# Attention's mask added behind the scores, over its nonzero blocks alone, and attention's first loads issued a stage earlier

## The chip, the cores and the metric

The kernel runs on one core of a Trainium2 chip. The metric is device time in microseconds (us) of the whole program. Engines are named as in the profile: PE (TensorE, matmuls), PEld (its weight loads), DVE (VectorE), ACT (ScalarE), POOL (GpSimd), SP (SyncE, which issues most DMAs). Every tile here is 128 partitions high.

## The reference, cut to what matters

Two layers on 1024 tokens of width 1024; layer 0 mixes tokens by windowed attention, layer 1 by a Fourier transform, and a mixture of 64 experts follows each. The change is in layer 0's attention: 16 heads of 64, 4 key heads, blocks of 128 queries.

```
for block b:                                    # 128 queries, 3 key tiles of 128 around them
    s_near = q_b @ k_window.T * 64**-0.5        # 384 keys (256 at both ends of the sequence)
    s_near = where(|query - key| <= 128, s_near, -inf)
    s_far  = q_b @ k_ctx.T * 64**-0.5           # 256 context keys, no mask
    p = softmax([s_near, s_far, sink_h])        # the sink only enters the sum
    o_b = p_near @ v_window + p_far @ v_ctx
```

## The kernel before, in words

The program is a row of stages; between two stages all engines meet at a barrier. `project_qkv` (lines 302 to 659) normalises and modulates the tokens, projects q, k and v, rotates q and k, transposes them, and beside that sums the layers' modulation rows on DVE from weights that SP streams in. Transposed q goes to DRAM, one tile of 128 queries at a time (`q_dram`, L428); `modc` is a 128 x 2048 buffer in which the last of those sums are made and from which they are written out (L395). SP leaves the stage when all these writes have landed (the waits at its end, under L374 in the trace).

`attend` (lines 662 to 938) then loads the mask, q tiles 0 and 1 and the sink logits (L721 to L724), and works in 64 steps p: 8 query tiles, and for each 8 pairs of heads. The two heads of a pair lie on partitions 0 to 63 and 64 to 127, so each score matmul uses 64 rows of the array. One step on PE is, in this order: `turn(p)` (L897: transposes of the probabilities, 10 blocks of 128, or 8 in the first and last query tile), every fourth step `denominators` (L925), `values` (L917, outputs of 64 rows, alternately 3 and 2 key blocks), and `scores(p + 2)`. `scores` first writes the mask into PSUM by a bf16 identity matmul (L873, over all near keys, though the mask's middle block is zero), adds the near scores to it (L875), and computes the context scores (L880, or L883, L884 and L886). Its last matmul waits on `near_mm`, the near scores' end, since two row halves of the array must not write one PSUM bank together. `score_mm` then releases DVE.

DVE takes the row maxima (`top`, L767 and L772), ACT the exponentials (L826), PE transposes them, and DVE and ACT copy the transposes out of PSUM (L780, L834). The scores of p + 2 lie in the same PSUM buffer as the transposes of p, so `scores(p + 2)` waits for both copies (`copied_d`, `copied_a`). Edge steps are those of the first and last query tile (p 0 to 7 and 56 to 63; 256 near keys), middle steps the other 48.

Of the kernel before, what the change touches and what calls it, by code (L numbers as in the profile page):

```python
# [14 lines left out]
BF16 = mybir.dt.bfloat16  # L15
# [7 lines left out]
P = 128  # L23
D = 1024
SEQ = 1024
CTX = 256
KT = D // P
NT = SEQ // P
# [174 lines left out]
def trunk(nc, A, out):  # L203
# [9 lines left out]
    with ExitStack() as whole:  # L213
# [35 lines left out]
        scatter_sems = [sem(f"added_l{l}") for l in range(DEPTH)]  # L249
        early_sum_in, early_ln_in = sem("early_sum_in"), sem("early_ln_in")  # L250

        def fetch_early(sp, layer):
# [48 lines left out]

        def project_qkv(kT, v):

# [7 lines left out]
            with ExitStack() as ctx:  # L311
                sb, ps, sem = pools(ctx)
                modc = sb("modc", [P, 2 * D])
                w_q, w_kv = sb("w_q", [P, KT, QW]), sb("w_kv", [P, KT, 2 * KVW])
# [39 lines left out]
                T_done, qT_done, kT_done = sem("qkT_mm"), sem("qT_done"), sem("kT_done")  # L354
                q_out = sem("q_out")
                w_ada = [A["w_ada"][l].rearrange("(p k) n -> p k n", k=KT) for l in range(DEPTH)]
# [17 lines left out]
                with nc.Block(no_gpsimd_drain=True) as block:  # L374
                    @block.sync
                    def _(sp):
# [29 lines left out]
                        def load_x(i):  # L406
                            sp.dma_start(x[:, 2 * i:2 * i + 2], A["x"][0][2 * i * P:(2 * i + 2) * P].rearrange("(t p) d -> p t d", p=P)).then_inc(x_in[i], 16)
# [5 lines left out]
                        for i in range(1, NT // 2):  # L413
                            load_x(i)
                        sp.wait_ge(cleared, 1)
# [245 lines left out]

        def attend(kT, v, w_o, oT):

# [5 lines left out]
            with ExitStack() as ctx:  # L669
                sb, ps, sem = pools(ctx)  # L670
                qT = sb("qT_in", [P, 2, KT, P])
                mask = sb("mask", [P, 3, P], BF16)
                identb = sb("identb", [P, P], BF16)
                sink, nsink = sb("sink", [P, H]), sb("nsink", [P, H])
                mx, nm = sb("mx", [P, 2, 2]), sb("nm", [P, H])
# [7 lines left out]
                psO, psR = ps("att_o", [P, 4, P]), ps("att_den", [P, 4, P])  # L683
                c_in, mask_in, set_up, own = sem("att_in"), sem("mask_in"), sem("att_set_up"), sem("att_own")
                q_in = [sem(f"q_in{i}") for i in range(2)]
                w_in, zeroed, zero_out = sem("w_o_in"), sem("zero_rows_done"), sem("zero_rows_out")
                near_mm, score_mm, max_done, exp_done = sem("near_mm"), sem("score_mm"), sem("max_done"), sem("exp_done")
                T_first, T_rest, copied_a, copied_d, pv_mm, o_done = (sem(n) for n in (
# [28 lines left out]
                with nc.Block(no_gpsimd_drain=True) as block:  # L717
                    @block.sync
                    def _(sp):
                        def load(t):  # L720
                            sp.dma_start(qT[:, t % 2].rearrange("p k c -> p (k c)"), q_dram[t]).then_inc(q_in[t % 2], 16)  # L721
                        sp.dma_start(mask[:].rearrange("p t s -> p (t s)").bitcast(mybir.dt.uint16), A["mask"]).then_inc(mask_in, 16)
                        load(0)
                        sp.dma_start(sink[:], A["attn_sinks"][0:1].to_broadcast([P, H])).then_inc(c_in, 16)  # L724
                        load(1)
                        for a in range(2):
# [29 lines left out]
                    def _(dve):  # L756
                        dve.tensor_copy(identb[:], ident[:]).then_inc(set_up, 1)
                        dve.wait_ge(c_in, 16)
                        dve.tensor_scalar(nsink[:], sink[:], -1.0, None, ALU.mult).then_inc(set_up, 1)
# [97 lines left out]
                    def _(pe):  # L857
                        pe.wait_ge(set_up, 1)
                        pe.wait_ge(mask_in, 16)

                        def scores(p):
                            t, h = heads(p)
                            kv, k = h // 4, h // 2
                            if p % PAIRS == 0:
                                pe.wait_ge(q_in[t % 2], t // 2 * 16 + 16)
                            at_least(pe, copied_a, p - 1)
# [4 lines left out]
                            far = [kT[j * HD:(j + 1) * HD, kv, (NT + 2) * P:(NT + 2) * P + CTX] for j in range(2)]  # L871
                            for j in range(2):
                                pe.matmul(sc[j][:, 0:W], identb[:], mask[:, slot(t, 0) - t:slot(t, 0) - t + len(tiles)], start=True, stop=False)  # L873
# [9 lines left out]
                            pe.matmul(sc[0][:, W:W + P], q[0], far[0][:, 0:P], start=True, stop=True)  # L883
                            pe.matmul(sc[1][:, W:S], q[1], far[1], start=True, stop=True)  # L884
                            pe.wait_ge(near_mm, p + 1)
                            last = pe.matmul(sc[0][:, W + P:S], q[0], far[0][:, P:CTX], start=True, stop=True)  # L886
                            last.then_inc(score_mm, 1)
# [1388 lines left out]
        with ExitStack() as ctx:  # L2276
            sb, _, _ = pools(ctx)
            kT = sb("kT", [P, KV_HEADS, KSLOTS * P])
            v = sb("v", [P, KSLOTS, KVW])
            project_qkv(kT, v)  # L2280
            w_o = beside(right, "w_o", [P, KT, D])
            oT = beside(right, "oT", [P, KT, SEQ])
            attend(kT, v, w_o, oT)
        moe(0, oT, w_o, logits, right)
# [27 lines left out]
```

## Time and profile before

| | us |
|---|---|
| median of 3 runs (2989.58 to 2992.18) | 2991.39 |
| the profiled execution's own time | 2985.72 |
| its span | 2983.9 |
| PE busy in the span | 2821.2 (95%) |
| DVE busy | 1748.6 (59%) |
| ACT busy | 502.8 (17%) |

The span runs from the first to the last instruction of the profiled execution. A busy PE is not PE at its peak: matmuls overlap, and a row's length holds the drain of its last matmul, so the distance between the starts of two rows is the better measure.
### The profile page before, as it was taken

The page shows a single profiled execution, that of the slowest core. Times are in us where ns is not written, and L with a number is a line of the kernel's source. Part 1 is how long each engine was busy: PE and PEld are TensorE (multiplying, and loading weights), DVE is VectorE, ACT ScalarE, POOL GpSimd, SP SyncE. Part 2 cuts the span into 40 slices and gives each one's busy share as a digit, 9 for nine tenths or more (in the row PEclk, how much of TensorE's full clock was granted, in tenths as well). Part 3 has the DMA queues.
Part 4 walks back from the last instruction along what each step waited for, and adds up shares of the span by engine and source line. Part 5 has one row for each costly group of instructions (what it writes and reads, how often), then busy time and mean ns, then how long its engine had stood idle before and what let it go on. Part 6 is the DMA issues. An engine that isn't in the chain of part 4 may idle for free. (4 is left out here: it accounts for less than half of the span.)

```text
span 2983.9 us, 40641 instructions
## 1 busy us (share of the span) xinstructions
PE 2821.2 (95%) x15188; PEld 1361.0 (46%) x15191; DVE 1748.6 (59%) x3359; ACT 502.8 (17%) x1060; POOL 531.8 (18%) x404
## 2 busy tenths in 40 slices
PE   8998999999899999999999698998999999999995
PEld 3444666454444444444444274543444444444442
DVE  4994555566656555555555545664565555555555
ACT  1113555201111111111111240011110111111113
POOL 0000000110022222222222211101222222222222
PEclk9998999999999999999999899998999999999998
DMA  9786200201599999999999622017989999998996
GB/s 365 255 276 205 80 15 8 76 29 50 222 331 333 312 304 317 314 352 328 349 308 310 216 91 83 29 50 290 306 287 329 291 372 316 321 350 272 309 337 198
DMA packets 147085, 715.00 MB, mean 240 GB/s; under 512 B 16702, under 2 KB 22078, under 8 KB 94665
## 3 DMA queue, kind: packets, MB, share of 16 engines
q1 hardware_dynamic: 104252, 556.14, 48.6%
q0 software_dynamic: 42336, 154.16, 20.9%
q8 instruction: 123, 2.02, 0.3%
q10 hardware_dynamic: 304, 2.11, 0.2%
q14 instruction: 70, 0.57, 0.1%
HBM read 597.50 MB, written 114.84 MB: 239 GB/s over the span
## 5 line engine op out<-in xcount | busy, mean ns | idle before, releaser
L1696 PE MATMUL exG<-ring,xT 128*32 128x512 f32 (+2 forms) x2352 | 683.6, 596 | 5.2 <-DMA ring<-in_exp_w_up_dram 3.5
L1507 DVE COPY xT<-exX 128x512 f32<-128x512 f32 x146 | 100.9, 691 | 683.3 <-PE exX L1684 683.0
L1696 PEld LDWEIGHTS exG<-ring,xT 128*32 128x32 f32 (+2 forms) x2352 | 240.2, 141 | 347.9 <-issue 343.5
L1730 PE MATMUL exD<-ring,ex_hT 128*32 128x512 f32 (+2 forms) x1176 | 356.1, 606 | 1.7 <-DVE w_fnet L1545 0.8
L1640 ACT ACTIVATE ex_hT<-exH 128x256 f32<-128x256 f32 x144 | 55.2, 383 | 1458.1 <-PE exH L1718 1458.1
L1513 DVE RECIPROCAL ex_e<-ex_e 128x256 f32<-128x256 f32 x142 | 248.9, 1753 | 4.9
L1696 PE MATMUL exG<-oT,xT 128*32 128x512 f32 (+2 forms) x592 | 193.1, 598 | 1.2 <-DVE xT L1507 1.2
L1454 POOL DMA_INDIRECT y_scratch<-w_fnet,idx_out x72 | 136.6, 1897 | 305.6 <-DMA y_scratch<-w_fnet,idx_out 165.3
L1454 POOL DMA_INDIRECT y_scratch<-w_o,idx_out x72 | 132.1, 1834 | 307.6 <-DMA y_scratch<-w_o,idx_out 171.7
L1477 DVE TENSOR_TENSOR mod<-place,slots 128x1024 bf16<-128x1024 f32 (+3 forms) x196 | 174.0, 911 | 5.3 <-PEq L234 4.7
L1696 PE MATMUL exG<-w_fnet,xT 128*32 128x512 f32 (+2 forms) x608 | 172.4, 599 | 4.8 <-DMA ring<-in_exp_w_up_dram 4.8
L1730 PEld LDWEIGHTS exD<-ring,ex_hT 128*32 128x32 f32 (+2 forms) x1176 | 116.3, 142 | 127.8 <-issue 126.9
L767 DVE TENSOR_REDUCE mx<-pair 128x2 f32<-128x1280 f32 (+1 forms) x64 | 91.2, 1425 | 126.4 <-PE pair L886 95.0
L1696 PE MATMUL exG<-w_o,xT 128*32 128x512 f32 (+2 forms) x464 | 148.2, 593 | 0.7 <-DVE xT L1507 0.7
L286 POOL TENSOR_TENSOR rstd<-var,halves 128x1 f32<-128x1 f32 x42 | 63.0, 1501 | 466.6 <-DVE var L272 466.6
L1443 POOL DMA_INDIRECT fT<-u_scratch,idx x72 | 71.2, 989 | 376.0 <-DVEq L1502 370.6
L1443 POOL DMA_INDIRECT oT<-u_scratch,idx x72 | 71.2, 988 | 367.3 <-DVEq L1502 351.9
L1696 PE MATMUL exG<-fT,xT 128*32 128x512 f32 (+2 forms) x432 | 122.5, 600 | 0.9 <-DVE xT L1507 0.9
L1251 PE MATMUL mixY<-w_fnet,fT 128*128 128x512 f32 x256 | 113.8, 603 | 6.1 <-PEq L234 4.7
L1251 PE MATMUL mixY<-w_o,oT 128*128 128x512 f32 x256 | 111.7, 594 | 3.2 <-PEq L234 1.8
L1272 PE MATMUL mixG<-sh_gate_up,u2T 128*128 128x512 f32 x256 | 112.6, 593 | 0.0
L636 PE MATMUL psQ<-w_q,uT 128*128 128x512 f32 x256 | 111.2, 592 | 0.0
(416 smaller groups left out, 4294.9 us busy)
## 6 DMA issues: line engine op xcount, KB each, us to landing
ring<-in_exp_w_gate_dram SPq DMA_DIRECT2D x64, 1024.0 KB, 10.1
ring<-in_exp_w_up_dram SPq DMA_DIRECT2D x64, 1024.0 KB, 14.3
ring<-in_exp_w_down_dram SPq DMA_DIRECT2D x64, 1024.0 KB
ada_w<-in_w_ada_dram SPq DMA_DIRECT2D x48, 512.0 KB, 5.5
oT<-in_exp_w_gate_dram SPq DMA_DIRECT2D x17, 1024.0 KB
oT<-in_exp_w_up_dram SPq DMA_DIRECT2D x17, 1024.0 KB
oT<-in_exp_w_down_dram SPq DMA_DIRECT2D x17, 1024.0 KB, 7.2
fT<-in_exp_w_gate_dram SPq DMA_DIRECT2D x17, 1024.0 KB
```

What stands on the lines that cost most here:

```text
L286: pool.tensor_tensor(r["rstd"][:], r["var"][:], halves[:], ALU.pow).then_inc(r["ready"], 1)
L636: last = pe.matmul(psQ[:, c], uT[:, k], cols, start=k == 0, stop=k == KT - 1)
L767: dve.tensor_reduce(mx[:, p % 2], pair[p % 2][:, 0:2 * width(p)[1]].rearrange("p (a s) -> p a s", a=2), AX, ALU.max).then_inc(own, 1)
L1251: last = pe.matmul(psY[:, c], src[:, k, t * P:(t + 1) * P], w[:, k, c * 512:(c + 1) * 512], start=k == 0, stop=k == KT - 1)
L1272: last = pe.matmul(psG[:], uT[:, t % DEEP, k], wgu[:, k], start=k == 0, stop=k == KT - 1)
L1443: pool.indirect_dma_start(out=xg[:, par], out_offset=None, in_=u_dram, in_offset=bass.IndirectOffsetOnAxis(ap=idx[:, par:par + 1], axis=0) ...
L1454: pool.indirect_dma_start(out=y_dram[layer], out_offset=bass.IndirectOffsetOnAxis(ap=idx_out[:, par:par + 1], axis=0), in_=yo[:, par], in_ ...
L1477: last = dve.tensor_tensor(hot[:, par, :, at:at + n], place[:, :, r:r + 1].to_broadcast([P, NT, n]), slots[:, start:start + n].unsqueeze(1 ...
L1507: dve.tensor_copy(xT[:, par, 0:KT // 2], psX[:, 0:KT // 2]).then_inc(xT_d, 1)
L1513: link(dve.reciprocal(e[:], e[:]))
L1696: last = pe.matmul(psG[par][p:p + m], xT[:, par, k, p:p + m], ring[s % RING][:, 0:2, k * FF:(k + 1) * FF], start=k == 0, stop=k == KT - 1)
L1730: last = pe.matmul(psD[p:p + m, c], hT[:, k * P + p:k * P + p + m], ring[s % RING][:, 2, k * D + c * 512:k * D + (c + 1) * 512], start=k = ...
```

## The change

Scores: far scores first, then near, then the mask, added by the same identity matmul over only the blocks that are not the query's own (the first and third of three, by a stride; one of two at the sequence's ends). In middle steps the near scores wait on `far_mm`, the end of the first far matmul. Loads: the q buffer becomes `modc` itself (`first_q`), mask and sink move out of `attend`; SP issues mask and sink in the projections ahead of the row sums' weights, and q tiles 0 and 1 before the last q tile is written. The projections end when those four loads have landed, and `attend`'s SP waits for the q writes.

```
@@ project_qkv, SP
                         for i in range(1, NT // 2):
                             load_x(i)
+                        sp.dma_start(mask[:]..., A["mask"]).then_inc(first_in, 16)
+                        sp.dma_start(sink[:], A["attn_sinks"][0:1].to_broadcast([P, HEADS])).then_inc(first_in, 16)
                         sp.wait_ge(cleared, 1)
...
+                            if s == N + 1:
+                                sp.wait_ge(acc_out, 48)
+                                for t in range(2):
+                                    sp.wait_ge(q_out, 16 * (t + 1))
+                                    sp.dma_start(modc[:, t * D:(t + 1) * D], q_dram[t]).then_inc(first_in, 16)
                             if s >= CT + 2:
                                 t = s - CT - 2
                                 sp.wait_ge(qT_done, t + 1)
                                 sp.dma_start(q_dram[t], qT[:].rearrange("p k c -> p (k c)")).then_inc(q_out, 16)
-                        sp.wait_ge(q_out, 16 * NT)
-                        sp.wait_ge(acc_out, 48)
+                        sp.wait_ge(first_in, 64)
@@ attend, SP
-                        (mask, load(0), sink, load(1))
+                        sp.wait_ge(q_out, 16 * NT)
@@ attend, scores(p)
-                            for j in range(2):
-                                pe.matmul(sc[j][:, 0:W], identb[:], mask[...], start=True, stop=False)
-                            for j in range(2):
-                                last = pe.matmul(sc[j][:, 0:W], q[j], near[j], start=False, stop=True)
-                            last.then_inc(near_mm, 1)
                             if len(tiles) < 3:
-                                pe.wait_ge(near_mm, p + 1)
                                 for j in range(2):
                                     last = pe.matmul(sc[j][:, W:S], q[j], far[j], start=True, stop=True)
-                                last.then_inc(score_mm, 1)
-                                return
-                            (far: sc[0] first 128, sc[1] 256, wait near_mm, sc[0] last 128)
+                                last.then_inc(far_mm, 1)
+                                for j in range(2):
+                                    pe.matmul(sc[j][:, 0:W], q[j], near[j], start=True, stop=False)
+                            else:
+                                pe.matmul(sc[0][:, W + P:S], q[0], far[0][:, P:CTX], start=True, stop=True).then_inc(far_mm, 1)
+                                pe.matmul(sc[1][:, W:S], q[1], far[1], start=True, stop=True)
+                                pe.matmul(sc[0][:, W:W + P], q[0], far[0][:, 0:P], start=True, stop=True)
+                                pe.wait_ge(far_mm, p + 1)
+                                for j in (1, 0):
+                                    pe.matmul(sc[j][:, 0:W], q[j], near[j], start=True, stop=False)
+                            edge = [i for i, k in enumerate(tiles) if k != t]
+                            for j in range(2):
+                                over = sc[j][:, 0:W].rearrange("p (s c) -> p s c", c=P)[:, edge[0]:edge[-1] + 1:2]
+                                last = pe.matmul(over, identb[:], mask[...:2], start=False, stop=True)
                             last.then_inc(score_mm, 1)
```

On PE, a middle step's scores between `values` and the next `turn` stood like this before (each semaphore stands under the name of the one that had its number first: early_in3 and early_in2 are the two copies, x_in0 is near_mm, x_in3 the exponentials):

```order
L917 MATMUL att_o<-pT,v 64x256 x2
L873 MATMUL pair_5<-mask,identb 128x384 [waits early_in3_3,early_in2_3]
L873 MATMUL pair_5<-mask,identb 128x384
L875 MATMUL pair_5<-kT,qT_in 128x384 x2
L883 MATMUL pair_5<-kT,qT_in 128x128
L884 MATMUL pair_5<-kT,qT_in 128x256
L886 MATMUL pair_5<-kT,qT_in 128x128 [waits x_in0_3]
L897 MATMUL pair_5<-ident,prob 128x128 [waits x_in3_3]
```

The mask's two rows stand first, and the wait on near_mm stands on the last score row. This is the same place now (w_kv_in is far_mm, early_in1 and early_in0 the copies, x_in1 the exponentials):

```order
L919 MATMUL att_o<-pT,v 64x256 x2
L879 MATMUL pair_5<-kT,first_q 128x128 [waits early_in1_3,early_in0_3]
L880 MATMUL pair_5<-kT,first_q 128x256
L881 MATMUL pair_5<-kT,first_q 128x128
L884 MATMUL pair_5<-kT,first_q 128x384 [waits w_kv_in_3]
L884 MATMUL pair_5<-kT,first_q 128x384
L888 MATMUL pair_5<-mask,identb 128x2x128 x2
L899 MATMUL pair_5<-ident,prob 128x128 [waits x_in1_3]
```

The mask moved from the front to the end, and each of its two matmuls went from 384 columns to two blocks of 128. At an edge step L873 (128x256, twice), L875 and L880 became L874 (far), L877 (near) and L888 (128x128, twice), and the wait between near and far is gone.

On SP, the projections' end and attention's start were these rows before (q_out and acc_out are the waits on the writes):

```order
L428 DMA qT_scratch<-qT 128x1024 [waits qT_done_3]
L395 DMA acc_scratch<-modc 128x2048 [waits acc_done_3]
L428 DMA qT_scratch<-qT 128x1024 [waits qT_done_3] x2
L374 UNCONDITIONAL_BRANCH [waits acc_out_3,q_out_3]
L718 UNCONDITIONAL_BRANCH [waits barrier_Pool_Activation_PE_DVE_SP_release]
L722 DMA mask<-in_mask_dram 128x384
L721 DMA qT_in<-qT_scratch 128x1024
L724 DMA sink<-in_attn_sinks_dram 128x16
L721 DMA qT_in<-qT_scratch 128x1024
L729 DMA w_o<-in_attn_w_o_dram 64x4x1024 x4
```

All four small loads stand behind the barrier (L718). Now the rows there are these:

```order
L395 DMA acc_scratch<-first_q 128x2048 [waits acc_done_3]
L435 DMA qT_scratch<-qT 128x1024 [waits qT_done_3]
L431 DMA first_q<-qT_scratch 128x1024 [waits q_out_1,acc_out_3]
L431 DMA first_q<-qT_scratch 128x1024 [waits q_out_1]
L435 DMA qT_scratch<-qT 128x1024 [waits qT_done_3]
L374 UNCONDITIONAL_BRANCH [waits attention_in_3]
L723 UNCONDITIONAL_BRANCH [waits barrier_Pool_Activation_PE_DVE_SP_release]
L731 DMA w_o<-in_attn_w_o_dram 64x4x1024 [waits q_out_1]
```

The two q loads stand ahead of the last q write, and the wait on all q writes stands behind the barrier, ahead of the load of `w_o`.

## Rows read from the trace of the kernel before

**Rows 1.** Waits of SP, 38 to 254 us (total, times, longest).

```profile
SPq L374 <- DMA qT_scratch<-qT: 2.2, 1, 2.2
```

**Rows 2.** Timeline of SP, ACT, DVE, PE around the stage boundary (start, length, instruction).

```profile
243.73 7.50 SPq L428 DMA_DIRECT2D qT_scratch<-qT  x2
...
251.58 1.02 ACT L558 ACTIVATE mod<-psT 128x1024 f32<-128x1024 f32 x1 [0.70 <-PE psT L616]
...
254.80 0.56 DVE L757 CAST identb<-ident 128x128 bf16<-128x128 f32 x1 [4.24 <-PEq L234]
...
258.57 0.59 PE L873 MATMUL pair<-mask,identb 128*128 128x256 bf16 x2 [7.03 <-DMA qT_in<-qT_scratch]
```

**Rows 3.** Stretches: PE, PEld, DVE, ACT, POOL busy us, PE's clock, DMA.

```profile
254.80:258.50 3.70, 0.00 (x0) 0.00 (x0) 0.56 (x1) 0.00 (x0) 0.48 (x1) 0.50 0.53 169
...
258.50:272.00 13.50, 12.53 (x46) 6.57 (x46) 5.24 (x9) 3.38 (x9) 0.00 (x0) 0.51 0.98 204
```

**Rows 4.** Timeline of PE, four middle steps.

```profile
357.61 0.50 PE L873 MATMUL pair<-mask,identb 128*128 128x384 bf16 x2
...
361.98 0.48 PE L873 MATMUL pair<-mask,identb 128*128 128x384 bf16 x2 [0.23 <-DVE pT L780]
...
366.49 0.50 PE L873 MATMUL pair<-mask,identb 128*128 128x384 bf16 x2
366.92 0.92 PE L875 MATMUL pair<-kT,qT_in 64*128 64x384 f32 x4
...
368.31 1.31 PE L897 MATMUL pair<-ident,prob 128*128 128x128 f32 x10
369.56 1.08 PE L917 MATMUL att_o<-pT,v 128*64 128x256 f32 x8
370.86 0.48 PE L873 MATMUL pair<-mask,identb 128*128 128x384 bf16 x2 [0.22 <-DVE pT L780]
...
375.81 0.50 PE L873 MATMUL pair<-mask,identb 128*128 128x384 bf16 x2
```

**Rows 5.** Timeline of DVE, the same steps.

```profile
368.42 1.49 DVE L767 TENSOR_REDUCE mx<-pair 128x2 f32<-128x1280 f32 x1 [2.15 <-PE pair L886]
...
370.02 0.69 DVE L780 COPY pT<-pair 128x512 f32<-128x512 f32 x1
```

**Rows 6.** Timeline of DVE and PE in the projections, after the first weights for the sums.

```profile
59.33 0.68 DVE L505 TENSOR_SCALAR mod<-mod 1x1024 f32<-1x1024 f32 x1 [5.78 <-DMA ada_w<-in_w_ada_dram]
...
74.09 1.28 DVE L281 SCALAR_TENSOR_TENSOR u<-u,rstd,mod 128x1024 f32<-128x1024 f32 x1 [0.52 <-POOL rstd L286]
...
79.44 1.04 PE L643 MATMUL psT<-ident,u 128*128 128x128 f32 x8
```

**Rows 7.** Timeline of PE, transposes in the projections, and bf16 before fp32 later on.

```profile
103.17 1.04 PE L654 MATMUL psqT<-ident,t 128*128 128x128 f32 x8
104.04 0.60 PE L656 MATMUL pskT<-ident,kr 128*128 128x128 f32 x4
...
760.27 0.38 PE L1324 MATMUL mixY<-r_cumb,onesb 128*128 128x512 bf16 x1
760.49 0.59 PE L1289 MATMUL mixD<-sh_down,sh_hT 128*128 128x512 f32 x1
```

**Rows 8.** Timeline of PE, edge steps of the last query tile.

```profile
520.71 0.39 PE L873 MATMUL pair<-mask,identb 128*128 128x256 bf16 x2
521.03 0.70 PE L875 MATMUL pair<-kT,qT_in 64*128 64x256 f32 x4
521.80 0.70 PE L880 MATMUL pair<-kT,qT_in 64*128 64x256 f32 x4
522.44 1.09 PE L897 MATMUL pair<-ident,prob 128*128 128x128 f32 x8
...
524.73 0.38 PE L873 MATMUL pair<-mask,identb 128*128 128x256 bf16 x2 [0.18 <-DVE pT L780]
...
537.55 0.39 PE L873 MATMUL pair<-mask,identb 128*128 128x256 bf16 x2
```

More of the change, by code:

```diff
@@ L250, in trunk @@
         early_sum_in, early_ln_in = sem("early_sum_in"), sem("early_ln_in")
+        q_out = sem("q_out")
         def fetch_early(sp, layer):
@@ L299, in post_norm, with project_qkv @@
             return normalise(dve, link, r, z, out, LN_EPS, n, lnp[:, 0], lnp[:, 1])
-        def project_qkv(kT, v):
+        def project_qkv(kT, v, modc, mask, sink):
             QUAD = 4
@@ L312, in project_qkv @@
                 sb, ps, sem = pools(ctx)
-                modc = sb("modc", [P, 2 * D])
                 w_q, w_kv = sb("w_q", [P, KT, QW]), sb("w_kv", [P, KT, 2 * KVW])
@@ L354, in project_qkv @@
                 T_done, qT_done, kT_done = sem("qkT_mm"), sem("qT_done"), sem("kT_done")
-                q_out = sem("q_out")
+                first_in = sem("attention_in")
                 w_ada = [A["w_ada"][l].rearrange("(p k) n -> p k n", k=KT) for l in range(DEPTH)]
@@ L414, in _ @@
                             load_x(i)
+                        sp.dma_start(mask[:].rearrange("p t s -> p (t s)").bitcast(mybir.dt.uint16), A["mask"]).then_inc(first_in, 16)
+                        sp.dma_start(sink[:], A["attn_sinks"][0:1].to_broadcast([P, HEADS])).then_inc(first_in, 16)
                         sp.wait_ge(cleared, 1)
@@ L659, in _, with attend @@
                                 whole_rows(2 * (s - N) + 1)
-        def attend(kT, v, w_o, oT):
+        def attend(kT, v, w_o, oT, first_q, mask, sink):
             W = 3 * P
@@ L670, in attend @@
                 sb, ps, sem = pools(ctx)
-                qT = sb("qT_in", [P, 2, KT, P])
-                mask = sb("mask", [P, 3, P], BF16)
+                qT = first_q[:].rearrange("p (i k c) -> p i k c", i=2, k=KT)
                 identb = sb("identb", [P, P], BF16)
-                sink, nsink = sb("sink", [P, H]), sb("nsink", [P, H])
+                nsink = sb("nsink", [P, H])
                 mx, nm = sb("mx", [P, 2, 2]), sb("nm", [P, H])
@@ L683, in attend @@
                 psO, psR = ps("att_o", [P, 4, P]), ps("att_den", [P, 4, P])
-                c_in, mask_in, set_up, own = sem("att_in"), sem("mask_in"), sem("att_set_up"), sem("att_own")
+                set_up, own = sem("att_set_up"), sem("att_own")
                 q_in = [sem(f"q_in{i}") for i in range(2)]
                 w_in, zeroed, zero_out = sem("w_o_in"), sem("zero_rows_done"), sem("zero_rows_out")
-                near_mm, score_mm, max_done, exp_done = sem("near_mm"), sem("score_mm"), sem("max_done"), sem("exp_done")
+                far_mm, score_mm, max_done, exp_done = sem("far_mm"), sem("score_mm"), sem("max_done"), sem("exp_done")
                 T_first, T_rest, copied_a, copied_d, pv_mm, o_done = (sem(n) for n in (
@@ L721, in load @@
                             sp.dma_start(qT[:, t % 2].rearrange("p k c -> p (k c)"), q_dram[t]).then_inc(q_in[t % 2], 16)
[L722 to L725, printed above, removed]
+                        sp.wait_ge(q_out, 16 * NT)
                         for a in range(2):
@@ L757, in _ @@
                         dve.tensor_copy(identb[:], ident[:]).then_inc(set_up, 1)
-                        dve.wait_ge(c_in, 16)
                         dve.tensor_scalar(nsink[:], sink[:], -1.0, None, ALU.mult).then_inc(set_up, 1)
@@ L858, in _ @@
                         pe.wait_ge(set_up, 1)
-                        pe.wait_ge(mask_in, 16)
                         def scores(p):
@@ L864, in scores @@
                             if p % PAIRS == 0:
-                                pe.wait_ge(q_in[t % 2], t // 2 * 16 + 16)
+                                at_least(pe, q_in[t % 2], t // 2 * 16)
                             at_least(pe, copied_a, p - 1)
@@ L871, in scores @@
                             far = [kT[j * HD:(j + 1) * HD, kv, (NT + 2) * P:(NT + 2) * P + CTX] for j in range(2)]
-                            for j in range(2):
-                                pe.matmul(sc[j][:, 0:W], identb[:], mask[:, slot(t, 0) - t:slot(t, 0) - t + len(tiles)], start=True, stop=False)
-                            for j in range(2):
-                                last = pe.matmul(sc[j][:, 0:W], q[j], near[j], start=False, stop=True)
-                            last.then_inc(near_mm, 1)
@@ L877, in scores @@
                             if len(tiles) < 3:
-                                pe.wait_ge(near_mm, p + 1)
                                 for j in range(2):
                                     last = pe.matmul(sc[j][:, W:S], q[j], far[j], start=True, stop=True)
-                                last.then_inc(score_mm, 1)
-                                return
-                            pe.matmul(sc[0][:, W:W + P], q[0], far[0][:, 0:P], start=True, stop=True)
-                            pe.matmul(sc[1][:, W:S], q[1], far[1], start=True, stop=True)
@@ L885, in scores @@
-                            pe.wait_ge(near_mm, p + 1)
-                            last = pe.matmul(sc[0][:, W + P:S], q[0], far[0][:, P:CTX], start=True, stop=True)
+                                last.then_inc(far_mm, 1)
[8 more added lines that the diff above has]
+                                    pe.matmul(sc[j][:, 0:W], q[j], near[j], start=True, stop=False)
@@ L887, in scores @@
+                            edge = [i for i, k in enumerate(tiles) if k != t]
+                            for j in range(2):
+                                over = sc[j][:, 0:W].rearrange("p (s c) -> p s c", c=P)[:, edge[0]:edge[-1] + 1:2]
+                                last = pe.matmul(over, identb[:], mask[:, tiles[edge[0]] - t + 1:tiles[edge[-1]] - t + 2:2], start=False, stop=True)
                             last.then_inc(score_mm, 1)
@@ L2279, in trunk @@
             v = sb("v", [P, KSLOTS, KVW])
-            project_qkv(kT, v)
+            first_q = sb("first_q", [P, 2 * D])
+            mask, sink = sb("mask", [P, 3, P], BF16), sb("sink", [P, HEADS])
+            project_qkv(kT, v, first_q, mask, sink)
             w_o = beside(right, "w_o", [P, KT, D])
             oT = beside(right, "oT", [P, KT, SEQ])
-            attend(kT, v, w_o, oT)
+            attend(kT, v, w_o, oT, first_q, mask, sink)
         moe(0, oT, w_o, logits, right)
```

## The prediction

> **What bounds the kernel now.** I read the busy shares first (PE 95% of the span), then the stretch that the change touches, attention and the stage boundary ahead of it, by waits, timelines and stretches. What follows attention starts when attention ends, so a microsecond taken from this stretch is one taken from the program.
>
> Three limits lie in it. First the boundary. ACT's last instruction of the projections ends at 251.58 + 1.02 = 252.60, but SP is held 2.2 us by the last q write, which it issued until 243.73 + 7.50 = 251.23 [rows 1, 2]. So SP is free at 253.43, and the first work behind the barrier, DVE's cast, starts 1.37 later, at 254.80. PE then stands still until 258.57, after 7.03 us of idleness, and what ends it is the load of q [rows 2].
>
> Second the clock. While PE stood still its granted clock was 0.50, the lower level (1.2 GHz), and it stayed there for the first matmuls: 0.51 over 258.5 to 272, with 12.53 us of PE work in it [rows 3].
>
> Third the steps. Four middle steps start at 357.61, 361.98, 366.49 and 370.86, and the next at 375.81: 4.37, 4.51, 4.37 and 4.95, together 18.20 [rows 4]. In the 4.51 and the 4.95 PE runs without a gap. The two of 4.37 carry a gap of 0.22 or 0.23 that DVE's copy ends [rows 4]; there the loop is: scores end, DVE's reduction of 1.49 starts (368.42), its copy starts at 370.02 and takes 0.69, and 0.15 after it the next scores start at 370.86 [rows 4, 5]. Both loops hold the score block once, so whatever shortens the block shortens the step; only how much of it counts differs.
>
> **The boundary.** With q, mask and sink loaded earlier and SP no longer held by the last write, ACT's end at 252.60 is the last to reach the barrier. With the same 1.37 behind it the cast starts at 253.97 and ends at 254.53; PE's first score follows 0.1 later, at 254.6, against 258.57. Gain 3.95 (3.5 to 4.4, since the 1.37 is one sample). What is late next is that cast, at which PE still waits.
>
> What pays for it hides. Mask and sink are issued ahead of the first weights for the row sums and push them back by some 0.8 us (two issues, each about 0.4). DVE already waits 5.78 us for those weights, and would start at 60.1 in place of 59.33; but the next thing PE needs of DVE is ready at 74.09 + 1.28 = 75.37 and asked for at 79.44 [rows 6]. There are 4.1 us of cover; were it gone, the cost would be the 0.8. The waits on the sums' write and on the first q writes have only the two loads and the last q write behind them on SP, and that write can't start before ACT's copy near 251 anyway. Behind `attend`'s new wait stand the load of `w_o`, needed 290 us later, and the zero rows.
>
> **The ramp.** If every matmul between 258.5 and 272 had run at the upper level, half of 12.53, 6.3 us, would be the most to gain [rows 3]. The least is the smaller score blocks of p = 0 to 3, of which much lies beside DVE and ACT while the pipeline fills: 1 us. PE's gap shrinks from 7.03 to about 254.6 - 251.5 = 3.1. I expect the clock to fall all the same, since a filling pipeline leaves PE idle again right behind the gap, and to rise somewhat sooner; nearer to the lower end, 2.5.
>
> **A middle step.** Three things go. (a) Columns: each mask matmul from 384 to 256, 2 x 128 / 2.4 GHz = 0.107. (b) One change of array shape. Eight transposes behind transposes take 104.04 - 103.17 = 0.87, or 0.109 each [rows 7]; ten between the 64-row scores and the 64-column `values` take 369.56 - 368.31 = 1.25, where 1.09 would be the transposes [rows 4], so two changes cost 0.16. The mask, 2 x 384 columns or 0.32, takes 366.92 - 366.49 = 0.43 with one change behind it [rows 4]. So one change is about 0.10. Before there were three in a step (values to mask, mask to scores, scores to transposes); now two, for mask and transposes both use the whole array, and bf16 before fp32 in the same shape costs nothing: 760.49 - 760.27 = 0.22 for 512 columns, 0.213 at 2.4 GHz [rows 7]. (c) The transposes' first weights can load behind the mask, the other 0.06 of the 0.16. The wait on `far_mm` in place of `near_mm` I set at nothing: either makes PE wait for one matmul's end and load the next weights late, once in a step.
>
> So a step in which PE is the limit loses up to 0.26. Where DVE's loop is, only what lies between the block's start and its last signal counts: one change before (mask to scores), one now (scores to mask), so 0.107 alone, 4.37 to 4.27. The 4.51 comes down to 4.27 and no further, as DVE's loop is then as long, and the 4.95 to 4.69. Sum 17.50, 0.70 less per four steps; 48 steps make 8.4. Bounds: columns alone 48 x 0.107 = 5.1 above; below, 48 x 0.26 = 12.5.
>
> **An edge step.** The block lasts 522.44 - 520.71 = 1.73 [rows 8]. The far scores start 521.80 - 521.03 = 0.77 behind the near ones, for work of 0.43 (256 columns, four cycles each for fp32, both heads side by side), so the wait between them costs 0.34. It goes, as do 0.107 of columns and (b) and (c): 0.34 + 0.11 + 0.10 + 0.06 = 0.60 for PE, 0.34 + 0.11 = 0.45 for DVE's loop; I take 0.43, as the shorter mask matmuls may be held by their weights. From 520.71 to 537.55 four steps take 16.84, and one that DVE's copy ends takes 524.73 - 520.71 = 4.02 [rows 8]; the four come to 3.59 + 3.59 + 3.59 + 4.03 = 14.80, or 2.04 less. Twelve edge steps beside the ramp's four: 6.1. Bounds 3.5 (a wait-like stall stays) and 7.2 (12 x 0.60).
>
> **Sum.** 3.95 + 2.5 + 8.4 + 6.1 = 20.95. The profiled execution's 2985.72 would become 2964.8; its time lies 5.7 under the median of the runs, 2991.39, and the forecast goes by the median: **2970.4**.
>
> **Rivals.** *The clock holds* over the shorter gap, so the ramp gives 5.5 (of at most 6.3): 24 less, 2967. For it: the gap is less than half as long. Against: a filling pipeline leaves PE idle about half the time.
>
> *DVE's loop limits nearly every step*, so that only columns and the removed wait count: 48 x 0.107 + 12 x 0.45 = 10.5, with 6.4 in front 16.9 less, 2974.5. For it: half the steps show it already [rows 4, 8]. Against: the other half shows no gap.
>
> *The masks' weights load late*: now that the masks stand behind matmuls in both halves of the rows, their weights might load only when these have ended. A matmul with new weights takes 0.109 [rows 7]; twice that is 0.22 a step, 13 over 60 steps, and 8 less remain, 2983.4. In the Trainium skill, "TensorE: Matmul & The Clock Gate", Part 3 (Packing small matmuls) says it: a weight load overlaps a running matmul only where the two use different row groups. Against: two masks took 0.43 with 0.32 of columns and a change of shape [rows 4], and transposes, each with its own weights, follow each other in 0.109 with no load between them [rows 7].
>
> *Little happens*: the first score finds another late input, such as a barrier that ends no sooner, and the ramp stays as slow, and the steps give columns alone: 1 + 5.1 + 3.5 = 9.6, 2982.
>
> *Slower*: the mask's output now goes to two blocks with a gap of 128 columns between them. If PE wrote such an output at a quarter of the rate, four cycles a column as fp32 has, two masks would take 0.85 instead of 0.21, and a middle step would lose 0.64 - 0.18 = 0.46, or 22 over 48 steps; against 12.6 won elsewhere that is 9.5 slower, 3001. It decides from 0.65 per mask pair (12.6 / 48 + 0.18 = 0.44 more than 0.21). Against: each block is 128 columns long without a break. No row before shows such an output. The Trainium skill, "PSUM — Partial Sum Buffer", section Specifications (TRN2), says that an access pattern with gaps slows matmuls significantly; no run here shows it yet.
>
> **How the numbers follow.** Forecast 62%, clock holds 14%, DVE's loop 11%, weights late 5%, little 4%, slower 4%. The first's own spread: boundary 3.5 to 4.4, ramp 1 to 4, middle 6 to 10, edges 4.5 to 7, so 15 to 25. For 8 in 10 I take 12.4 to 27.4 less, since runs of one kernel differ by 2.6: 2964 to 2979. A measurement of this kernel tells about 0.2%, 6 us. All but the last case and most of "little" are faster by more: faster 0.92, same 0.04, slower 0.04.
>
> **What would show it.** Right: the first score near 254.6 with no DMA as its releaser; middle steps at 4.27, 4.27, 4.27 and 4.69, edge steps at 3.6; the mask row about 0.21 long to the next transposes, and these 1.09 + 0.09 long; a clock of 0.50 for less than 12.53 us of PE work. Wrong: mask rows that start over 0.3 apart, middle steps above 4.37, a DMA wait of DVE or PE in the projections that wasn't there, or a clock that falls in the middle of attention.

## The result, and the profile after

The changed kernel takes 2962.53 us (median of 4 runs, 2959.3 to 2964.56) against 2990.48 (4 runs, 2986.69 to 2992.18): a ratio of 0.9909 [0.9895, 0.9923], 28 us less. The forecast was 21 less, 2970.4, with 2964 to 2979 as its range; the time lies 1.5 below it. In a second comparison, on another occasion, the same kernel took 2964.75 against 2985.16 (17 runs, 2980.63 to 2991.78), 0.9928 [0.9915, 0.994], or 20.4 less. The two intervals share 0.9915 to 0.9923, about 23 to 25 us; that is where they overlap, and not an interval of its own. By the traces, the stage behind attention starts at 553.19 and 551.20 us in the two profiles of the kernel before and at 528.77 and 529.28 in the two of the changed one: 21.9 to 24.4 earlier.

The profiled execution took 2959.3 us with a span of 2957.5, 26.4 less than the span of before. The table splits this pair of traces where PE starts the score block of a step p:

| part of the span | before | after | less | forecast |
|---|---|---|---|---|
| start to the first score | 258.57 | 253.96 | 4.61 | 3.95 |
| ramp, p = 0 to 4 | 18.31 | 13.98 | 4.33 | 2.5 |
| edge steps, p = 4 to 8 | 16.83 | 14.77 | 2.06 | 6.1, all edge steps |
| middle steps, p = 8 to 56 | 218.38 | 208.92 | 9.46 | 8.4 |
| edge steps, p = 56 to 63 | 29.49 | 25.98 | 3.51 | in the 6.1 |
| p = 63 to the next stage's start | 11.62 | 11.16 | 0.46 | in the 6.1 |
| everything behind attention | 2430.73 | 2428.73 | 2.00 | 0 |

The boundary, from the timeline after: start, duration, engine, line, what it does, and in brackets the idle time before it and what ended it.

```profile
250.53 0.32 SPq L435 DMA_DIRECT2D qT_scratch<-qT  x1
251.20 1.02 ACT L564 ACTIVATE mod<-psT 128x1024 f32<-128x1024 f32 x1 [0.70 <-PE psT L622]
253.34 0.56 DVE L759 CAST identb<-ident 128x128 bf16<-128x128 f32 x1 [3.16 <-PEq L234]
253.96 1.22 PE L874 MATMUL pair<-kT,first_q 64*128 64x256 f32 x4 [2.79 <-DVE nsink L760]
```

SP's last write no longer holds the barrier. ACT ends at 251.20 + 1.02 = 252.22, the cast starts 1.12 behind it, and PE's first score waits for DVE after 2.79 us of idleness, where it waited for a DMA after 7.03 [rows 2]. From ACT's end to the first score it is 253.96 - 252.22 = 1.74, and 1.73 or 1.74 in all nine profiles with the early loads and this set-up; before it was 258.57 - 252.60 = 5.97, and 5.97 to 6.69 in the three profiles without them. The first score's own time is the poorer measure: in the same nine profiles it lies anywhere from 253.6 to 257.4, since ACT ends earlier or later.

What pays for the early loads stayed hidden:

```profile
59.38 0.68 DVE L511 TENSOR_SCALAR mod<-mod 1x1024 f32<-1x1024 f32 x1 [6.20 <-DMA ada_w<-in_w_ada_dram]
74.13 1.28 DVE L282 SCALAR_TENSOR_TENSOR u<-u,rstd,mod 128x1024 f32<-128x1024 f32 x1 [0.52 <-POOL rstd L287]
79.06 1.04 PE L649 MATMUL psT<-ident,u 128*128 128x128 f32 x8
```

DVE waits 0.42 longer for the weights than in [rows 6], which is within the scatter (5.12 to 6.86 over ten profiles with the early loads, 5.78 to 6.33 over three without), and what PE needs of it is ready at 75.41, 3.7 before PE asks. SP issues the mask's load at 46.22. The row of PE that starts next, in the kernel before and then in the changed one:

```profile
47.47 1.04 PE L643 MATMUL psT<-ident,u 128*128 128x128 f32 x8
```

```profile
47.09 1.04 PE L649 MATMUL psT<-ident,u 128*128 128x128 f32 x8
```

From there to ACT's end it is 252.60 - 47.47 = 205.13 before and 252.22 - 47.09 = 205.13 after, and 205.13 to 205.15 in all 13 profiles of this document. So the early loads cost nothing on the way to ACT's end, and the 0.38 by which ACT ends earlier here was there before the mask's load was issued.

The ramp, in windows of the trace after: stretch, its length, busy time (instructions) of PE, PEld, DVE, ACT and POOL, TensorE's granted clock, DMA share, GB/s.

```profile
251.30:253.80 2.50, 0.00 (x0) 0.00 (x0) 0.46 (x2) 0.93 (x1) 0.50 (x1) 1.00 0.52 210
253.90:257.10 3.20, 3.15 (x14) 2.05 (x16) 0.64 (x3) 0.00 (x0) 0.00 (x0) 0.50 0.69 136
257.30:267.90 10.60, 7.90 (x64) 5.19 (x60) 6.60 (x12) 6.05 (x16) 0.00 (x0) 1.00 1.04 204
```

The clock falls as PE starts again, to 0.50 (1.2 GHz), and is back at 1.00 some 3.3 us later; before, it was 0.51 over 13.5 us of the ramp [rows 3].

Middle steps, PE's timeline after:

```profile
343.86 0.37 PE L879 MATMUL pair<-kT,first_q 64*128 64x128 f32 x1
...
345.25 0.39 PE L888 MATMUL pair<-mask,identb 128*128 128x256 bf16 x2
345.48 1.25 PE L899 MATMUL pair<-ident,prob 128*128 128x128 f32 x10
...
348.13 0.34 PE L879 MATMUL pair<-kT,first_q 64*128 64x128 f32 x1 [0.38 <-DVE pT L781]
...
352.36 0.36 PE L879 MATMUL pair<-kT,first_q 64*128 64x128 f32 x1
...
356.61 0.34 PE L879 MATMUL pair<-kT,first_q 64*128 64x128 f32 x1 [0.38 <-DVE pT L781]
...
359.30 0.60 PE L927 MATMUL att_den<-ident,den_spread 128*128 128x128 f32 x4
...
361.27 0.37 PE L879 MATMUL pair<-kT,first_q 64*128 64x128 f32 x1
```

The steps are 4.27, 4.23, 4.25 and 4.66, 17.41 for 18.20 in [rows 4]. The two masks take 345.48 - 345.25 = 0.23. The fourth step is the longest, because PE sums the denominators in it (L927).

Edge steps after:

```profile
499.26 0.70 PE L874 MATMUL pair<-kT,first_q 64*128 64x256 f32 x4
499.80 0.60 PE L877 MATMUL pair<-kT,first_q 64*128 64x256 f32 x4
500.33 0.28 PE L888 MATMUL pair<-mask,identb 128*128 128x128 bf16 x2
500.45 1.04 PE L899 MATMUL pair<-ident,prob 128*128 128x128 f32 x8
...
502.83 0.70 PE L874 MATMUL pair<-kT,first_q 64*128 64x256 f32 x4 [0.32 <-DVE pT L781]
...
514.05 0.70 PE L874 MATMUL pair<-kT,first_q 64*128 64x256 f32 x4
```

The block lasts 1.19 in place of 1.73 [rows 8], the second scores follow the first after 0.54 in place of 0.77, and four steps take 14.79 in place of 16.84.

### The profile page after: what moved, and what is told of

Its sections match the earlier page's. It is cut to its first block and busy times, and to the rows that moved or that the text cites. A ratio compares the mean times of both kernels' runs of the same rounds, so it can differ in the third digit from the quotient of the medians.

```text
span 2957.5 us, 40642 instructions
## 1 busy us (share of the span) xinstructions
PE 2794.2 (94%) x15190; PEld 1353.3 (46%) x15191; DVE 1747.5 (59%) x3359; ACT 503.4 (17%) x1060; POOL 530.8 (18%) x404
## 6 DMA issues: line engine op xcount, KB each, us to landing
ring<-in_exp_w_up_dram SPq DMA_DIRECT2D x64, 1024.0 KB, 13.9
oT<-in_exp_w_up_dram SPq DMA_DIRECT2D x17, 1024.0 KB, 13.9
fT<-in_exp_w_gate_dram SPq DMA_DIRECT2D x17, 1024.0 KB, 10.2
```

## The experiments

Two things stood open: the ramp, which gave 4.33 and not 2.5, and the 2.00 behind attention, which the change does not touch. For the ramp the theories were a shorter low clock because the gap in front is shorter, against the form of the score block; for the 2.00, scatter against an effect of the change.

**The changed kernel again, and before again.** No edit.

> The changed kernel once more, unaltered. In the first profiles attention and the boundary gave 24.4 us of the 26.4 between the two spans (first score 4.6 earlier, ramp to the score of p = 4 4.3 shorter, 12 edge steps and the tail 6.0, 48 middle steps 9.45), and 2.0 came from behind attention. Theory A: the part behind attention is scatter of the clock and the DMAs; then the stages behind attention have lengths that differ from the first profile's by some 2 us either way, and the gain over more runs lies at 24 to 26. Theory B: the change also shortens what follows; then the stages behind attention are again about 2 us shorter than before's, and the gain is 27 to 28.

Measured: 2964.75, ratio 0.9928 [0.9915, 0.994]. In the profile the steps repeat to 0.1 (ramp 13.87, middle 208.87), but what lies behind attention took 2438.36 us, 9.6 more than in the first profile of the same kernel. That is theory A's scatter; the gain of 20.4 is less than the 24 to 26 it expected.

> The kernel before, unaltered, for a second profile of its ramp and of the stages behind attention. Ramp 18.3 again, low clock for 13 us after the first matmul. If what lies behind attention is scatter, its length (2430.7 in the first profile; 2428.3 to 2438.4 in nine profiles of other kernels) falls anywhere in 2428 to 2439; if the changes shorten it, at 2433 or more.

Measured: ramp 16.80 (18.31 at first, and expected again), middle 218.37, behind attention 2428.86 (2430.73 at first); 2981.86 us. Over the 13 profiles of all kernels that part lies between 2428.3 and 2438.4, without an order that follows the kernels. So nothing shows the 2.00 to be a term of the change, and one profile of each kernel can't carry such a difference.

**The early loads alone.** The changed kernel with the score block of before:

```
- (mask behind the scores, far scores first, wait on far_mm)
+ pe.matmul(sc[j][:, 0:W], identb[:], mask[...], start=True, stop=False)
+ pe.matmul(sc[j][:, 0:W], q[j], near[j], start=False, stop=True)  # near_mm
+ pe.wait_ge(near_mm, p + 1)
+ ... far scores
```

> The early loads with the scores as they were before. Theory A (each part pays for itself, and the low clock behind the boundary is the ramp's term): first score near 254, ramp 3 to 4 us shorter than the 18.3 before, steps as before (4.38, 4.50, 4.38, 4.94), time 7.5 to 9 us under before. Rival (the ramp is shorter because of the smaller score blocks, not because of the gap): ramp 17 to 18, time 5 to 6 under before.

Measured: 2981.29, ratio 0.9988 [0.998, 0.9997], 3.9 less. PE's ramp (p = 0, 2, 3, 4), and the clock in windows:

```profile
253.56 0.61 PE L873 MATMUL pair<-mask,identb 128*128 128x256 bf16 x2 [2.79 <-DVE nsink L760]
...
262.19 0.61 PE L873 MATMUL pair<-mask,identb 128*128 128x256 bf16 x2 [0.69 <-ACT pT L835]
...
267.67 0.39 PE L873 MATMUL pair<-mask,identb 128*128 128x256 bf16 x2 [0.69 <-ACT pT L835]
...
271.87 0.39 PE L873 MATMUL pair<-mask,identb 128*128 128x256 bf16 x2
```

```profile
253.60:266.60 13.00, 12.11 (x45) 6.37 (x46) 4.64 (x7) 3.38 (x9) 0.00 (x0) 0.50 0.92 190
266.80:271.80 5.00, 4.24 (x32) 2.35 (x30) 2.58 (x5) 2.69 (x8) 0.00 (x0) 1.00 1.06 204
```

With PE's gap down to 2.79 the ramp is still 271.87 - 253.56 = 18.31, and the clock is low for 13 us. The shorter gap gives the boundary and nothing of the ramp: the rival's case, and not theory A's.

**The mask behind the scores alone.** The kernel before with the new score block:

```
- pe.wait_ge(near_mm, p + 1)                # and the mask ahead of the near scores
+ far scores; pe.wait_ge(far_mm, p + 1) in middle steps only
+ near scores; pe.matmul(over, identb[:], mask[...], start=False, stop=True)
```

> The new order of the scores with the loads as they were before. Theory A: first score near 258.5 behind 7 us of idle PE, a low clock of some 13 us as before, ramp 1 to 2 us shorter, steps 4.26, 4.24, 4.25, 4.66 as in the changed kernel, time 16 to 17.5 us under before. Rival (the ramp's gain belongs to the smaller blocks): ramp 3 to 4 us shorter, time 19 to 20 under before. With e1 the two gains make that of the changed kernel if nothing but these parts is at work; if something behind attention gains too, the sum is 2 to 3 short.

Measured: 2968.19, ratio 0.995 [0.9937, 0.9963], 17.0 less.

```profile
257.79 1.23 PE L874 MATMUL pair<-kT,qT_in 64*128 64x256 f32 x4 [7.05 <-DMA qT_in<-qT_scratch]
...
264.74 0.70 PE L874 MATMUL pair<-kT,qT_in 64*128 64x256 f32 x4 [0.74 <-ACT pT L834]
...
268.30 0.70 PE L874 MATMUL pair<-kT,qT_in 64*128 64x256 f32 x4 [1.33 <-DVE pT L780]
...
271.91 0.70 PE L874 MATMUL pair<-kT,qT_in 64*128 64x256 f32 x4
```

```profile
257.80:263.10 5.30, 5.24 (x23) 3.19 (x24) 2.09 (x4) 1.33 (x4) 0.00 (x0) 0.50 0.88 207
263.30:271.80 8.50, 6.43 (x54) 4.62 (x53) 5.30 (x10) 4.55 (x11) 0.00 (x0) 1.00 1.04 205
```

The gap is the old 7.05, and yet the ramp is 14.12 and the clock rises 5.3 to 5.5 us after the first score. So the ramp's gain belongs to the block, as the rival has it, though the time alone (17.0 less) would have spoken for theory A's 16 to 17.5. The two halves of the change add up within the noise: the medians give 3.9 + 17.0 = 20.9 beside 20.4 for both in the same comparison, and the ratios 3.6 + 14.9 = 18.5 beside 21.5. That the first sum is so close is luck.

**The whole mask behind the scores.** Columns that are all zero are added again:

```
- over = ...; pe.matmul(over, identb[:], mask[edge tiles], start=False, stop=True)
+ pe.matmul(sc[j][:, 0:W], identb[:], mask[all of W], start=False, stop=True)
```

> As the changed kernel, but the mask behind the scores covers all near keys again (384 columns, 256 at the edges). Theory A (columns go straight into both loops, two matmuls of 128 columns or 0.107 a step): middle steps 4.36, 4.35, 4.36, 4.77, 64 steps 6.8 us, so 6 to 7.5 us over the changed kernel. Rival 1 (the gaps between the two blocks cost something): less than that, since the whole mask has no gaps. Rival 2 (the position alone makes the gain): time as the changed kernel within 1.5 us.

Measured: 2971.6, ratio 0.9957 [0.9944, 0.9969], 6.85 over the changed kernel beside it (2964.75). Middle steps:

```profile
347.51 0.37 PE L879 MATMUL pair<-kT,first_q 64*128 64x128 f32 x1
...
348.90 0.50 PE L886 MATMUL pair<-mask,identb 128*128 128x384 bf16 x2
349.24 1.25 PE L897 MATMUL pair<-ident,prob 128*128 128x128 f32 x10
...
351.88 0.34 PE L879 MATMUL pair<-kT,first_q 64*128 64x128 f32 x1 [0.37 <-DVE pT L781]
...
356.22 0.36 PE L879 MATMUL pair<-kT,first_q 64*128 64x128 f32 x1
```

Two masks without a gap in their output take 0.34, two with it 0.23: the difference is the 0.107 of columns, and the gaps cost nothing. It goes straight into the step: 4.36, 4.34, 4.37 and 4.76 here, each 0.10 to 0.11 over the changed kernel's step. The place, together with the new order of far and near scores, is read against the early loads alone (4.38, 4.50, 4.38, 4.94): 0.16 and 0.18 where PE sets the step, 0.01 to 0.02 where DVE's loop does. The ramp stays at 13.96, so it is not the columns that shorten it. No run moves the mask without the order of the scores, so the two stay one term.

**The wait between far and near scores put back**, first in all edge steps, then in the ramp's four alone:

```
  last.then_inc(far_mm, 1)
+ pe.wait_ge(far_mm, p + 1)          # the second kernel: if p < 4
  for j in range(2): near scores
```

> The changed kernel with a wait put back between far and near scores in all 16 edge steps (where near_mm stood before). With early loads alone the ramp to the score of p = 4 took 18.3 us as before, and with the new scores alone 14.1, so the ramp's term belongs to the scores. Theory C (the waits inside the score blocks leave PE so sparse that the clock stays low for some 13 us of the ramp, and without them it rises after 3 to 5): first score near 254, clock 0.50 until about 267, ramp 17 to 18.3, twelve edge steps 0.25 to 0.34 longer each; time 6 to 8 us over the changed kernel. Rival D (the mask's place or its fewer columns ended the low clock, not the wait): ramp 14 to 15, edge steps as in theory C, time 3 to 4.5 over.

Measured: 2967.66, ratio 0.9937 [0.9921, 0.9952]. An edge block, and then the ramp's clock in a second profile of this kernel, whose first score starts at 257.40:

```profile
502.49 0.70 PE L874 MATMUL pair<-kT,first_q 64*128 64x256 f32 x4
503.26 0.70 PE L878 MATMUL pair<-kT,first_q 64*128 64x256 f32 x4
503.89 0.28 PE L889 MATMUL pair<-mask,identb 128*128 128x128 bf16 x2
```

```profile
258.40:268.40 10.00, 9.18 (x39) 5.20 (x38) 4.09 (x6) 3.38 (x9) 0.00 (x0) 0.50 0.99 205
```

The second scores are 0.77 behind the first, as they were before [rows 8], and the four edge steps are 3.88, 3.94, 3.89 and 4.37 for 3.57, 3.61, 3.56 and 4.05 in the changed kernel: 0.31 to 0.33 a step, as the 0.34 of the prediction has it. By the times this kernel and the next can't be told from the changed one (0.9928 [0.9915, 0.994]), which was not run on this occasion; the traces have to decide.

> The same wait in the four steps p = 0 to 3 alone, so that every later step is that of the changed kernel. Theory C: ramp 17 to 18.3 with a low clock until about 267, later steps 3.56 to 3.61 and 4.24 to 4.66 as in the changed kernel, time 3 to 4.5 us over it. Rival D: ramp at most 1 longer, time within 1.5 of it.

Measured: 2966.07, ratio 0.9924 [0.991, 0.9939]; ramp 16.43, the clock low for 10.2 us. Its first score starts at 255.34, and that of its second profile at 255.53; the clock of the one and then of the other:

```profile
256.30:266.30 10.00, 9.18 (x39) 5.19 (x40) 4.01 (x6) 3.39 (x9) 0.00 (x0) 0.50 0.97 202
```

```profile
255.80:259.00 3.20, 3.14 (x14) 1.23 (x12) 0.67 (x1) 0.00 (x0) 0.00 (x0) 0.50 0.60 177
259.20:269.00 9.80, 7.27 (x52) 4.34 (x50) 5.25 (x9) 5.41 (x14) 0.00 (x0) 1.00 1.05 206
```

The same two kernels were profiled once more.

> The kernel with the wait in all edge steps again, for its ramp alone. Two ramps with the wait behind the far scores took 15.7 and 16.4 us with a low clock of 6.8 and 10.2, between the changed kernel's 14 (3.4) and 18.3 (13 to 13.7 from the first matmul on) of the old order. Theory C1 (the wait is the whole cause, and the two were lucky): ramp 17 to 18.3 now. Theory C2 (the wait is a part, the mask's place ahead of the scores another): ramp 15.5 to 16.5 again.

> The kernel with the wait in the first four steps again, for its ramp alone. C1: ramp 17 to 18.3. C2: 15.5 to 16.5.

These second executions took 2970.68 and 2968.07, single runs, with ramps of 16.38 and 14.93. Over the four profiles the wait makes the ramp 15.65, 16.38, 16.43 and 14.93, with a low clock of 6.2, 10.2, 10.2 and 3.4 us from the first score on, for 13.9 to 14.1 and 3.3 to 5.5 without it. In the last of the four the clock rose as early as without the wait, and the ramp is still 0.95 longer than in the changed kernel's first profile: that much is the wait's stall itself, and the other 0.7 to 1.5 comes with the clock.

Whether the wait also makes the clock stay low is not shown. In the four profiles the clock fell 0.6 before, 0.9 behind, 0.9 behind and 0.2 behind the first score; in the five with the new block, the short gap and no wait, between 0.2 before and 0.7 behind it. The only profile with the wait in which it fell within that stretch is the last, and there the clock was low no longer than without the wait. So the moment of the fall is a rival that these runs don't separate from the wait.

The old block is another matter: in all three of its profiles the clock stayed low longer (7.9 to 13.2 us from the first score on) than in any of the six with the new block and no wait. The moment of the fall does not account for that: behind the long gap the clock fell 3.9 and 5.7 us before the first score with the old block and 4.8 before it with the new one, and from the first score on it was low for 13.2, 7.9 and 5.5. None of the four ramps is as long as 18.31, but before itself was once 16.80. So the stall is a part of the cause, and the rest is the old block's form with no single part of it shown. A short mask ahead of the scores, which would have told its place from the rest, was not tried.

**The denominators one step later.** The step of 4.66 is PE's; the one behind it has a gap of 0.38 that DVE's copy ends. Moving the sums there:

```
- if p >= 4 and p % 4 == 0:                 # PE: denominators
+ if (5 <= p < N and p % 4 == 1) or p == N:
- if p >= 4 and p % 4 == 0:                 # ACT: shares
+ if p >= 5 and p % 4 == 1:
```

> The changed kernel with the transposes of the denominators moved from the steps p % 4 == 0, in which PE has no gap, to the next step, in which it waits 0.8 to 1.0 us for DVE's copy; ACT's copy of them moves along. Theory A (DVE's loop of 4.25 bounds a step wherever PE's work is less): the step of 4.66 falls to 4.25 and the others stay, so 0.4 per four middle steps and 0.45 per four edge steps: 6 to 6.8 us under the changed kernel. Rival (ACT's exponentials come later in those steps by 0.6 and become the limit): the 4.66 falls but the step behind the moved one grows by 0.3 to 0.4, time within 2 of the changed kernel.

Measured: 2954.54 (5 runs, 2952.64 to 2959.68), ratio 0.9894 [0.9877, 0.9911], 32 less than before. The changed kernel was not run on this occasion, so its distance from it is read from the steps.

```profile
341.80 0.36 PE L879 MATMUL pair<-kT,first_q 64*128 64x128 f32 x1
...
344.50 0.60 PE L927 MATMUL att_den<-ident,den_spread 128*128 128x128 f32 x4
345.03 1.08 PE L919 MATMUL att_o<-pT,v 128*64 128x256 f32 x8
...
346.05 0.37 PE L879 MATMUL pair<-kT,first_q 64*128 64x128 f32 x1
...
354.56 0.34 PE L879 MATMUL pair<-kT,first_q 64*128 64x128 f32 x1 [0.37 <-DVE pT L781]
```

All four steps are now 4.23 to 4.26: the denominators' 345.03 - 344.50 = 0.53 stand in the step whose gap of 0.38 is gone. (The 0.8 to 1.0 of the expectation is too long for that gap.) The middle takes 203.87 for 208.92, and the edge steps 0.43 and 0.82 less: 6.3 together, as theory A has it.

**Its set-up early as well.** The cast of the identity and the negated sinks are made at the end of the projections, and the waits for them go:

```
+ dve.tensor_copy(identb[:], ident[:])      # end of the projections on DVE
+ dve.tensor_scalar(nsink[:], sink[:], -1.0, None, ALU.mult)
- pe.wait_ge(set_up, 1)
```

> As the kernel with later denominators, and the cast of the identity and the negated sink are made on DVE at the end of the projections, where it is idle, so that attention's first matmul waits for the barrier alone. Theory A: first score 0.6 us earlier behind the barrier (from 2.8 us of idle PE to 2.2), everything else the same: 0.6 under that kernel, 7 under the changed one. Rival (the clock's state in the ramp decides, whatever the 0.6): ramp 1 or more longer or shorter than 14.

Measured: 2955.85, ratio 0.9892 [0.9876, 0.9909], no difference from the kernel it starts from. ACT's last row of the projections and PE's first score:

```profile
251.08 1.02 ACT L567 ACTIVATE mod<-psT 128x1024 f32<-128x1024 f32 x1 [0.69 <-PE psT L625]
...
253.21 1.23 PE L871 MATMUL pair<-kT,first_q 64*128 64x256 f32 x4 [2.17 <-PEq L234]
```

PE's gap is 2.17 in place of 2.79, and the first score comes 253.21 - 252.10 = 1.11 behind ACT's end in place of 1.73: the 0.62 that was expected. The first score is 0.88 earlier than the 254.09 of the kernel it starts from; the other 0.26 is ACT ending earlier in this profile. The 2431.61 behind attention, in place of 2428.26, covers the gain up. Inconclusive by the time; by the trace 0.6.

## Why the prediction was right or wrong

**The boundary** (3.95): right in its mechanism. ACT's end took SP's place, no DMA releases the first score, and PE's gap shrank by 4.24. The release behind ACT was 1.12 and not 1.37, so that the term measures 5.97 - 1.74 = 4.23, inside its bounds of 3.5 to 4.4. The 4.61 lies outside them, by the 0.38 that ACT ends earlier (252.22 for 252.60), which is none of the change's. The price of the early loads, 0.8 of delay under cover, did not show at all.

**The ramp** (2.5): this is the step that failed. "I expect the clock to fall all the same, since a filling pipeline leaves PE idle again right behind the gap, and to rise somewhat sooner" puts the rise of the clock down to the shorter gap. The runs show that it helps nothing: with it and the old block the ramp is 18.3, with the old gap and the new block 14.1. The prediction did count the smaller blocks ("1 us", as the least), but not that the block's form also goes with how soon the clock rises: low for 7.9 to 13.2 us from the first score on with the old block, for 3.3 to 5.5 with the new one. The size was 4.33 in this pair, 1.83 over the forecast; against the other profile of before it would have been 2.8 to 2.9, so part of it is that kernel's scatter. Which part of the block's form does it stays open, but for the wait's stall of 0.95.

**Middle steps** (8.4): right in kind, 1.06 short. Two of four steps still end in DVE's copy, the 4.51 came down to their length, and the 4.95 stayed PE's, as forecast. They are up to 0.04 below their figures, 0.09 in four (17.41 for 17.50), and twelve times that makes the 1.06. The wait on `far_mm`, set at nothing beside that on `near_mm`, left no trace: the steps that PE sets lost 0.28 and 0.29, where 0.26 was the most expected. No run takes it out.

**Edge steps** (6.1): 2.06 + 3.51 + 0.46 = 6.03. Each of its terms was met: the wait 0.3, and steps of 3.6.

**The median** (2991.39 - 20.95): the time, 2962.53, lies 7.9 under the forecast. The profiled pair accounts for 5.5 of that: 1.83 from the ramp, 1.06 from the middle steps, 0.66 from the boundary, less 0.07 in the edge steps, and 2.00 behind attention that is scatter. The other 2.4 is scatter too: the profiled execution of before lay 5.7 under its median and that of after 3.2 under its own. "Runs of one kernel differ by 2.6" rested on three runs; seventeen of the same kernel spread over 11 us. The range's lower end was too near for that, and the ramp alone would not have carried the time past it. The second comparison's 2964.75 lies inside the range. That its 20.4 less stands so near the sum's 20.95 is luck as well, for by the traces the parts gained 21.9 to 24.4.

**The rivals.** The clock did not hold: it fell in every profile, though for 3.4 us only in the changed kernel's two, so the ramp's 4.33 lies between the forecast's 2.5 and that rival's 5.5, by another way than the one it named. DVE's copy still ends two of four middle steps, but the PE-bound ones gained too (4.51 to 4.23, 4.95 to 4.66). Late weights are refuted: the masks take 0.23 and the transposes stand directly behind. The Trainium skill, "TensorE: Matmul & The Clock Gate", Part 3, has a weight load overlap a running matmul only where the row groups differ, which would have them late; no row here shows it. "Little" and "slower" are refuted by the steps: four of them lost 0.79, where columns alone give 0.43, and a mask pair takes 0.23, far from the 0.65 at which the gap would have cost time. The Trainium skill, "PSUM — Partial Sum Buffer", section Specifications (TRN2), has access patterns with gaps slow matmuls significantly; here, with unbroken blocks of 128 columns, 0.23 against 0.34 without gaps is the rate of the columns alone.

## What to carry to other kernels

A wait of PE between two groups of its own matmuls costs its stall in each step, 0.31 to 0.33 us in the edge steps here; look for waits that the order of the work can do without. Where the pipeline fills again after a gap, look at the granted clock too, in more than one profile: the form of the first block went with 3 us at the low clock or 13. Measure a boundary from what releases it (ACT's end here), and not from the start of the program. When one engine's loop sets most steps and another's the rest, move work from the long step into the idle time of a short one: here that took another 6.3 us out of attention. Take the scatter of a kernel from many runs, or from parts of the trace that the change can't reach, before a bound is drawn.

## What was not expected of the hardware

With the same 2.79 us of idleness in front, the clock stayed at 0.50 for 13.0 us of the ramp with the old score block and for 3.3 with the new one (it had fallen 0.5 and 0.2 before the first score); it stayed low in the first although PE was busy for 12.11 of the 13.0. Over all profiles it stayed low, from the first score on, for 7.9 to 13.2 us with the old block (three), for 3.3 to 5.5 with the new one (six) and for 3.4 to 10.2 with the new one and the wait (four). The same code gave 3.4 in one profile and 10.2 in another: there the clock had fallen 0.2 and 0.9 us behind the first score. The moment of its rise is no fixed number of a kernel, and what decides it stays open here.
